# Value and channel projections of an encoder block: high and low weights as one 512-column operand, halves added at eviction

## The edit

The high and low parts of a weight block, which lay side by side in SBUF, become one tensor of two halves (low in half 0, high in half 1). In a V or U tile one matmul with the stationary high tokens now runs over both halves, 512 columns into the whole bank; the product of the low tokens with the high weights is accumulated into the second half. Per 128 rows of the contraction that is two matmuls in place of three. The tile's two halves are then added at eviction: ScalarE copies the first half to SBUF, and VectorE adds the second half to it in place, behind a new semaphore. Before, VectorE alone copied V tiles and ScalarE alone U tiles. ScalarE's eviction moves to the start of its step, for all kinds of tile. Q and K tiles keep their matmuls.

```diff
@@ -230,8 +230,8 @@
 
 
         wraw = [at(f"wraw{i}", kb, [P, KT, WB]) for i, kb in enumerate((64, 80, 48))]
-        wlow = [at(f"wlow{i}", kb, [P, KT, WB], F32R) for i, kb in enumerate((64, 80, 48))]
-        whigh = [at(f"whigh{i}", kb, [P, KT, WB], F32R) for i, kb in enumerate((72, 88, 56))]
+        wboth = [at(f"wboth{i}", kb, [P, 2, KT, WB], F32R) for i, kb in enumerate((64, 80, 48))]
+        wlow, whigh = ([w[:, half, :, :] for w in wboth] for half in range(2))
         RING_W = (2, 3)
         qT = [at(f"qT{s}", 96, [P, 2, SEQS[s][1]]) for s in range(2)]
         kT = [at(f"kT{s}", 104, [P, 2, SEQS[s][1]]) for s in range(2)]
@@ -333,6 +333,7 @@
         f_tab, f_e, f_eev, f_f, f_x, f_ab, f_out, f_zero = (sem(n) for n in (
             "f_tab", "f_e", "f_eev", "f_f", "f_x", "f_ab", "f_out", "f_zero"))
         a_w, a_exp, a_T, a_ev, a_b, a_m, a_f = (sem(n) for n in ("a_w", "a_exp", "a_T", "a_ev", "a_b", "a_m", "a_f"))
+        ev_half = sem("ev_half")
         r_top, r_idf, r_iT, r_fin = (sem(n) for n in ("r_top", "r_idf", "r_iT", "r_fin"))
         r_clear, r_pick, g2_ld, g2_T, r_wrz, r_wr = (sem(n) for n in ("r_clear", "r_pick", "g2_ld", "g2_T", "r_wrz", "r_wr"))
 
@@ -409,13 +410,17 @@
                 return None, None
 
             def by_dve(p):
-                return tiles[p].kind in "VK"
+                return tiles[p].kind != "Q"
 
             def evicted(p):
 
                 done = sum(1 for q in range(p + 1) if by_dve(q) == by_dve(p))
-                before = sum(1 for r in range(s) for t in TILES[r] if (t.kind in "VK") == by_dve(p))
+                before = sum(1 for r in range(s) for t in TILES[r] if (t.kind != "Q") == by_dve(p))
                 return (ev_d if by_dve(p) else ev_a), before + done
+
+            def halves(p):
+
+                return sum(1 for r in range(s) for t in TILES[r] if t.kind in "VU") + sum(1 for t in tiles[:p + 1] if t.kind in "VU")
 
             def loads_before(b):
 
@@ -503,7 +508,7 @@
                                                             ap=[[NROWS * TOEP - 1, P], [TOEP, HEADS], [1, P]])).then_inc(t_tab, 16)
 
                     def store_values(g):
-                        last = max(p for p in range(block_end[3 * g]) if by_dve(p))
+                        last = max(p for p in range(block_end[3 * g]) if tiles[p].kind in "VK")
                         sp.wait_ge(*evicted(last))
                         sp.dma_start(vrows[g, base:base + n, :].rearrange("(t p) c -> p t c", p=P), vnat[:, 0:nt, :]).then_inc(vn_st, 16)
 
@@ -632,11 +637,10 @@
                                 par, j = t.i // (nt // 2), t.i % (nt // 2)
                                 two = a[:, j // 2, k, (j % 2) * 2 * P:(j % 2 + 1) * 2 * P]
                                 return two.rearrange("p (i r) -> p r i", r=2)[:, par, :]
-                            bank = ps[:, 6 + p % 2, 0:WB]
+                            bank = ps[:, 6 + p % 2, :]
                             for k in range(KT):
-                                pe.matmul(bank, tokens(X, k), whigh[w][:, k, :], start=k == 0, stop=False)
-                                pe.matmul(bank, tokens(X, k), wlow[w][:, k, :], start=False, stop=False)
-                                mm = pe.matmul(bank, tokens(XL, k), whigh[w][:, k, :], start=False, stop=k == KT - 1)
+                                pe.matmul(bank, tokens(X, k), wboth[w][:, :, k, :], start=k == 0, stop=False)
+                                mm = pe.matmul(bank[:, WB:2 * WB], tokens(XL, k), whigh[w][:, k, :], start=False, stop=k == KT - 1)
                         mm.then_inc(p_mm, 1)
 
                     def scores(k):
@@ -794,10 +798,14 @@
                             act.activation(class_rows(qT[s], t.g)(hp, c),
                                            ps[:, 6 + p % 2, :].rearrange("p (i r) -> p i r", r=classes_apart(s, t.g)), ACT.Copy,
                                            scale=HD ** -0.5).then_inc(ev_a, 1)
-                        else:
+                        elif t.kind == "U":
                             if t.g == 0 and t.i == 0:
                                 act.wait_ge(vn_st, 16 * (st0 + NG))
-                            act.activation(ub[s][t.g][:, t.i, :], ps[:, 6 + p % 2, 0:WB], ACT.Copy).then_inc(ev_a, 1)
+                            act.activation(ub[s][t.g][:, t.i, :], ps[:, 6 + p % 2, 0:WB], ACT.Copy).then_inc(ev_half, 1)
+                        elif t.kind == "V":
+                            if t.g and t.i == 0:
+                                act.wait_ge(vn_st, 16 * (st0 + t.g))
+                            act.activation(vnat[:, t.i, :], ps[:, 6 + p % 2, 0:GW], ACT.Copy).then_inc(ev_half, 1)
 
                     def exps(k):
                         g, i, t = units[k]
@@ -836,6 +844,8 @@
                     if nt > 4:
                         square(4)
                     for p in range(len(tiles)):
+                        if tiles[p].kind != "K":
+                            evict(p)
                         if p < nt:
                             if s == 0:
                                 toep_even(2 * p)
@@ -850,8 +860,6 @@
                             if p == 3:
                                 for b in range(1, R):
                                     high_block(act, b)
-                        if not by_dve(p):
-                            evict(p)
                         g, j = slot(p)
                         if g is not None:
                             if 0 <= j - 2 < U:
@@ -917,9 +925,9 @@
                             dve.tensor_copy(class_rows(kT[s], t.g)(hp, c),
                                             ps[:, 6 + p % 2, :].rearrange("p (i r) -> p i r", r=classes_apart(s, t.g))).then_inc(ev_d, 1)
                         else:
-                            if t.g and t.i == 0:
-                                dve.wait_ge(vn_st, 16 * (st0 + t.g))
-                            dve.tensor_copy(vnat[:, t.i, :], ps[:, 6 + p % 2, 0:GW]).then_inc(ev_d, 1)
+                            to = vnat[:, t.i, :] if t.kind == "V" else ub[s][t.g][:, t.i, :]
+                            dve.wait_ge(ev_half, halves(p))
+                            dve.tensor_tensor(to, ps[:, 6 + p % 2, WB:2 * WB], to, ALU.add).then_inc(ev_d, 1)
 
                     def biased(k):
                         g, i, t = units[k]
```

## The computation

```python
def encoder(x, ...):
    xn = rmsnorm(x, norm1_g[l])
    proj = xn @ w_in[l]                       # (tokens, 1024) @ (1024, 3*768 + 768)
    q = proj[..., :ATT_W]                     # ATT_W = 768: 3 groups x 4 heads x 64
    k = proj[..., ATT_W:2 * ATT_W]
    v = proj[..., 2 * ATT_W:3 * ATT_W]
    u = proj[..., 3 * ATT_W:]                 # the channels that are Fourier mixed
    # three groups of dilated windowed attention on q, k, v, merged by their denominators
    # 2-D Fourier mixing of u; gates; output projection; expert choice with 16 experts
```

## The kernel as it stood

| what | value |
|---|---|
| median of 3 runs | 3107.31 us (3106.09 to 3110.0) |
| profiled execution, its own time | 3108.49 us |
| its span | 3106.7 us |
| TensorE busy | 2976.3 us (96%) |
| VectorE busy | 1888.8 us (61%) |
| ScalarE busy | 1457.8 us (47%) |
| mean granted TensorE clock | 0.978 |
| DMA | 565.35 MB, 182 GB/s |

### Profiler output for the unedited kernel

How to read it: one execution, slowest core, us unless ns; L and a number is a source line. 1 busy time by engine, 2 the same in 40 slices (tenths; PEclk the granted TensorE clock), 3 DMA queues, 4 the chain that set the end, 5 groups by cost and what they waited for, 6 DMA issues and landing times.

```text
span 3106.7 us, 44928 instructions
## 1 busy us (share of the span) xinstructions
PE 2976.3 (96%) x17588; PEld 2650.7 (85%) x17588; DVE 1888.8 (61%) x2710; ACT 1457.8 (47%) x1931; POOL 170.5 (5%) x176
## 2 busy tenths in 40 slices
PE   8999999999779899599999999999999999999997
PEld 7887947888668788499999999999999999999996
DVE  4332234344267543487777777778777777777877
ACT  3322313333233232365555556556555555655655
POOL 0000000001100000200000100100000100110000
PEclk9999999999889999799999999999999999999999
DMA  5212104335243133667777777777777776787776
GB/s 177 70 49 69 45 6 130 102 95 176 82 161 98 32 105 129 212 227 245 226 252 249 237 233 247 241 238 244 244 224 254 248 236 234 245 244 235 247 242 245
DMA packets 487556, 565.35 MB, mean 182 GB/s; under 512 B 23851, under 2 KB 398259, under 8 KB 487340
## 3 DMA queue, kind: packets, MB, share of 16 engines
q1 hardware_dynamic: 474748, 518.24, 51.4%
q0 software_dynamic: 12720, 45.88, 5.5%
HBM read 524.59 MB, written 39.47 MB: 182 GB/s over the span
## 4 chain that ended last, share of the span: by engine, by line
PE 56%; DVE 1%; ACT 1%; DMA 0%; issue 0%; POOL 0%; POOLq 0%; DVEq 0%; ACTq 0%
PE ps L1695 26%; PE ps L1697 12%; PE ps L1729 4%; PE ps L1730 4%; PE ps L1733 4%; PE ps L1731 4%; PE ps L1734 4%; PE ps L1678 0%; PE ps L1680 0%; ACT fsquare L1814 0%; DMA xgS<-normed,idx_inS 0%; DVE early L1891 0%; ACT wh L1755 0%; DVE wl L1830 0%; DVE raw L1891 0%
## 5 line engine op out<-in xcount | busy, mean ns | idle before, releaser
L1695 PE MATMUL ps<-xsplit,wh 128*128 128x384 f32 x4096 | 1168.2, 360 | 2.7 <-DVE xsplit L1837 2.7
L1697 PE MATMUL ps<-xsplit,wl 128*128 128x192 f32 x4096 | 1028.7, 251 | 0.0
L1830 DVE TENSOR_TENSOR wl<-raw,wh 128x2048 fp32r<-128x2048 f32 x384 | 876.6, 2283 | 90.7 <-ACT wh L1755 89.6
L1755 ACT ACTIVATE wh<-raw 128x2048 fp32r<-128x2048 f32 x384 | 733.8, 1912 | 310.1 <-PE ps L1734 295.8
L1697 PEld LDWEIGHTS ps<-xsplit,wl 128*128 128x128 f32 x4096 | 785.9, 192 | 0.6
L1695 PEld LDWEIGHTS ps<-xsplit,wh 128*128 128x128 f32 x4096 | 770.5, 188 | 3.5 <-issue 2.9
L1772 ACT ACTIVATE low<-ps 128x384 f32<-128x384 f32 x256 | 125.7, 491 | 435.1 <-PE ps L1697 435.1
L1846 DVE TENSOR_TENSOR gu<-ps,low 128x384 f32<-128x384 f32 x256 | 142.8, 558 | 220.6 <-ACT low L1772 220.6
L1438 DVE TENSOR_TENSOR plow<-praw,phigh 128x1024 fp32r<-128x1024 f32 x96 | 118.9, 1238 | 162.3 <-ACT phigh L1343 162.0
L1729 PE MATMUL ps<-wh,hsplit 128*128 128x512 f32 x508 | 200.2, 394 | 1.8 <-DVE wl L1830 1.8
L1730 PE MATMUL ps<-wh,hsplit 128*128 128x512 f32 x508 | 198.3, 390 | 0.0
(11 more groups left out here) (263 smaller groups left out, 4316.5 us busy)
## 6 DMA issues: line engine op xcount, KB each, us to landing
raw<-in_w_exp_gate_dram SPq DMA_DIRECT2D x128, 1024.0 KB, 5.4
raw<-in_w_exp_up_dram SPq DMA_DIRECT2D x128, 1024.0 KB, 7.9
raw<-in_w_exp_down_dram SPq DMA_DIRECT2D x128, 1024.0 KB, 6.9
wraw<-in_w_in_dram SPq DMA_DIRECT2D x24, 1024.0 KB, 5.2
praw<-in_w_gate_dram SPq DMA_DIRECT2D x96, 256.0 KB, 3.1
praw<-in_w_out_dram SPq DMA_DIRECT2D x48, 256.0 KB, 2.9
praw<-in_w_four_br_dram SPq DMA_DIRECT2D x24, 384.0 KB, 3.5
xres<-in_x_dram POOLq DMA_DIRECT2D x3, 2048.0 KB, 11.0
```

The costliest lines, as they stand in the source:

```text
L1695: pe.matmul(ps[:, bank, 0:2 * CAP], wh[:, q % AHEAD, tile], xsplit[:, k, :, :].rearrange("p s t -> p (s t)"), start=k == 0, stop=False)
L1697: mm = pe.matmul(ps[:, bank, CAP:2 * CAP], wl[:, q % AHEAD, tile], xsplit[:, k, 0, :], start=False, stop=k == KT - 1)
L1755: act.activation(cut_part(wh, q), raw_part(q), ACT.Copy).then_inc(w_high, 1)
L1830: dve.tensor_tensor(cut_part(wl, q), raw_part(q), cut_part(wh, q).bitcast(F32), ALU.subtract).then_inc(w_cut, 1)
```

## Timing with the edit

About level: a run takes 0.23% more time than it did.

The changed kernel took 3115.62 us (median of 9 runs, 3113.54 to 3116.66), the kernel before beside it 3107.31 us (9 runs): ratio 1.0023, 95% interval 1.0013 to 1.0033. It is slower by 8 us, where no change to slightly faster was forecast. The profiled execution of the changed kernel is its fastest, span 3111.8 us against 3106.7, so the two traces show 5 of the 8 us.

What follows compares the result with a forecast made beforehand. The prediction took TensorE to bound the value and channel stages. It summed -7.5 us of matmul gain, +2 for the last evictions and +1.5 for second-sequence waits to -4 us: 3103.5 us, range 3098.5 to 3109.

Steps and rivals of the forecast that it cites:

- Matmul spacing, and 7.5 us of gain: V and U tiles: 227 plus 120 ns replaces three matmuls of 120, 13 ns a step, about 7.5 us over 72 tiles.
- The last eviction behind the merge weights: At each sequence's end VectorE adds the last tile only after the merge weights, releasing TensorE 1 us later.
- The second sequence's late VectorE: TensorE's 3.1 us wait for a turned block and its wait for a low weight block grow, together 1.5 us.
- The way in which it could end slower: Attention-covered tiles: loop of bias, exponentials, copy, sum outlasts a tile's step, 0.4 us over some 40 steps, about 3115 us.
- The chance of 0.12 for slower: Whole kernel slower by over 0.2%: 0.12, against 0.63 for within 0.2% and 0.25 for faster.

## Review

### Why the prediction was wrong

The main cause of the 8 us is the eviction by two engines, above all in the second sequence. With the changed matmuls and the old evictions (the product with the low weights is then left out of the result) the kernel took 0.9993 of the time before (0.9983 to 1.0003); the whole change took 1.0023 (1.0013 to 1.0033). The difference of 0.0030 is 9 us, give or take 4 by the two intervals, and it is the price of the copy, the sum and their place in the engines' orders. With the evictions kept and the matmuls nearly undone the ratio was 1.0027. Most of that price is paid in the second sequence: with the V and U tiles of that sequence as before and those of the first one changed, the ratio was 0.9998 (0.9988 to 1.0008).

The forecast was a sum, -7.5 us of gain + 2 + 1.5 us of cost = -4 us. Two terms failed: the gain was about 2 us, and the late VectorE of the second sequence, put at 1.5 us, cost far more. Either error alone would have moved the forecast to about +1.5 us (-2 + 3.5, or -7.5 + 9), still inside the stated range; both together make +7.

- *Matmul spacing, and 7.5 us of gain.* Three matmuls of 120 ns were to become one of 227 and one of 120, 0.1 us less in each of 72 tiles. The spacing was right where a tile has TensorE to itself: 0.107 us a tile over eleven U tiles of the first sequence, 347 ns a pair. The size was wrong, since I multiplied it by all 72 tiles. With the matmuls changed alone, the twelve U tiles beside attention gave 0.07 us each, their pairs being 353 ns apart, and the sixteen V tiles of the later groups 0.06 us each; why the pairs are farther apart there, no run shows. In the second sequence the eight V tiles of the later groups gave 0.13 us together and twelve U tiles 0.40, because a faster tile only lengthened waits: TensorE's wait for the turned block (the transposed exponentials, which VectorE copies) went from 3.1 to 3.4 us, that for the maxima from 0.4 to 0.9. Over all tiles that is 4.1 us, the whole span was 2.7 us shorter, and the ratio says 2 us. The 13 ns themselves are the spacings of 120 and 227 ns less 107 and 213 ns, which is one column a cycle at 2.4 GHz; at the lower level of 1.2 GHz 512 columns took 427 ns, just twice 213. The Trainium skill, page "TensorE: Matmul & The Clock Gate", section "Back-to-back issue gap", gives 2.5 ns as the fixed part of an isolated matmul. This case's traces, where a weight load stands before every matmul (17012 of each), show about 13 ns instead; by the page's figure the estimate of the gain would have been a fifth as large, 1.4 us.
- *The last eviction behind the merge weights, 1 us in each sequence.* Right in the first sequence, half in the second: TensorE's wait rose from 0.56 to 1.45 us and from 0.56 to 1.09 us. The reason given was half right too. About 0.5 us in each is the distance from ScalarE's copy to VectorE's sum; VectorE's work on the merge weights added 0.4 us in the first sequence and nothing in the second.
- *The second sequence's late VectorE, 1.5 us.* Right in kind, wrong in size. TensorE's wait for the turned block rose from 3.1 to 4.5 us and that for the low weight block from 2.7 to 4.6, 3.3 us together, and the wait for the maxima by 1.1. I priced each by an eviction's own duration (0.42 us) once or twice. What the traces show is that VectorE doesn't catch up between tiles: its negated maxima of four successive U tiles came 1.1, 1.5, 1.8 and 2.1 us later than before, a third of a microsecond more with each sum, and the turned block 2.5 us, while TensorE's tiles themselves started 1.1 to 1.3 us later. And the low block waits for an order I hadn't looked at: ScalarE's new copy of a V tile waits for the tile's matmuls and stands ahead of the rounding of the next weight blocks, which before ran meanwhile. Put ahead of the copies of tiles 2 and 3, the rounding brought TensorE's wait from 4.6 to 3.2 us; put ahead of the copy of tile 3 alone it left 4.2 us, because then that copy was late and with it VectorE's sum. With the U tiles of the second sequence put back on top of that, the wait for the turned block was 3.1 us again, and the kernel 4.6 us faster by the medians than with the rounding moved ahead of tile 3 alone.
- *The way in which it could end slower.* It named 3115 us, which is what came, but that is luck. Its own sum, 16 us less 4 on top of 3107, gives 3119, and its mechanism did not occur. The loop of bias, exponentials, copy and sum did not become longer than a tile's step in the first sequence: its tiles beside attention were shorter by 0.03 to 0.10 us each in the changed kernel, as with the matmuls alone. The chance of 0.12 for slower was too small, since VectorE of the second sequence, where the profile showed TensorE waiting 3.1 us for it, got 24 sums that each wait for ScalarE's copy.
- *What stays open.* Against the kernel with the matmuls changed alone, the traces put 1.9 of the 9 us on the low block, 3.6 on the U tiles of the second sequence up to the Fourier stage (the last eviction's 0.5 is in it) and 0.9 on the first sequence's last eviction, 6.4 in all. Some of the U tiles' share is clock. From 1030 to 1045 us the granted clock was 0.89 before, 0.77 in the changed kernel, and 1.00 with the change in the first sequence alone, where the same instructions took 1.5 us less than before; no run separates the clock's part from the waits'. Another 1.6 us is a slow first Q tile after the low block. All five traces with a wait of 3.2 us or more ahead of it had that loss, but so had one of the three with 2.7 us, and there these tiles were unchanged; so it can't be put down to the change for certain. The first sequence's first V block ended 0.4 to 1.4 us later than before from trace to trace, 0.6 us with the old evictions. The rest was not located; the changed kernel's profiled execution is 2 us faster than its median.

### What to carry to other kernels

An eviction split over two engines ties two in-order programs to each other. Before giving an engine a copy that it hadn't, read what stands behind that place in its order and can now start only when the matmuls of the tile have ended; here the step from copy to sum cost 0.5 us and the lost head start of the next weights 1.4 us. A gain in the spacing of matmuls came in full only in tiles that TensorE had to itself: multiply it by those tiles. Where another engine is already behind, price what you add there once for each tile, and the gain at next to nothing.

### What the runs showed of the hardware

- The clock of TensorE after a wait. After 4.6 us of idleness the changed kernel's first Q tile started its matmuls 427 ns apart instead of 227, which is 512 columns at 1.2 GHz, for some 3 us. In TensorE's timeline of the changed kernel each row shown is three matmuls after the one above it, and the last two are 1.28 us apart:

```profile
892.23 0.50 PE L630 MATMUL ps<-xh,wboth 128*128 128x512 f32 x1 [4.60 <-DVE wboth L443]
...
893.33 0.63 PE L630 MATMUL ps<-xh,wboth 128*128 128x512 f32 x1
...
894.61 0.63 PE L630 MATMUL ps<-xh,wboth 128*128 128x512 f32 x1
```

  The mean granted clock from 885 to 905 us was 0.91 there and 1.00 in the kernel before. It is no function of the wait alone: the kernel before restarted at about 230 ns after 2.7 us there, and the kernel with the first sequence changed alone lost 1.6 us in that tile after the same 2.7 us. Of eight traces two lost nothing in that tile and six 1.4 to 1.6 us, none something between.
- Two 256-column stretches of SBUF, 8 KB apart, as one 512-column moving operand stream as fast as one: 347 ns with the 256-column matmul, the sum of the 227 and 120 ns of uniform runs.
- VectorE's sum of 256 PSUM columns with an SBUF operand takes 0.42 us, as its plain copy did.
- From the start of ScalarE's copy of 256 PSUM columns to the start of VectorE's sum that waits for it, 0.48 us passed in the changed kernel, and 0.49 us at the last tile.
